# GpSimd's expert blocks 6 to 29 written out, with table columns as indices

### What does this kernel compute?

```python
xn2 = rmsnorm(x, p["ffn_norm_w"]).reshape(B * T, D_MODEL)
y = x + hier_moe(xn2, ...).reshape(B, T, D_MODEL)

def hier_moe(x2d, w_rg, b_rg, w_re, b_re, w_gate, w_up, w_down):   # N tokens, 4 groups of 8 experts
    g_logits = x2d @ w_rg + b_rg;  g_prob = softmax(g_logits);  grp = argmax(g_logits)
    e_in = (x2d @ w_re + b_re).reshape(N, 4, 8)[:, grp]
    top_v, top_i = top_k(e_in, 2)
    top_w = softmax(top_v) * g_prob[grp];  expert_id = grp * 8 + top_i
...
    h = silu(xb @ w_gate[e]) * (xb @ w_up[e])          # w_gate, w_up: 1024 x 512
    y_rows = h @ w_down[e]                             # w_down: 512 x 1024
    return segment_sum(y_rows * row_w, row_tok)        # each token: sum over its 2 experts
```

### What was edited?

Blocks 6 to 29 are issued by straight code in place of a loop, so that every block number is a constant. Their indices are columns of slot_table itself (for x_rows of blocks up to 7, of first_at, which now holds 8 columns), and neither the fields nor the index column are copied first. The three scatters of a block go in the order y_sample, y_prompt, group_rows (before: group_rows, y_prompt, the gather of the next block's residual, y_sample). Blocks 0 to 3 get a row buffer each (two more are added), and their residual gathers are all issued at the start. The scatters of the token facts are issued in three parts with gathers of x_rows between them. VectorE's computation of the facts is cut in two: the first piece (places) stands ahead of the weight splits of block 0's up product, the second (facts) where all of it stood. Blocks 30 and on copy six fields in place of ten.

```diff
@@ -1780,20 +1780,21 @@
...
+        R.order = Own(dve, order_own)
         dve.wait_ge(R.x2_stored, 16 * NR)
+        dve.wait_ge(R.y_begun, 16 * NR)
         dve.tensor_copy(R.own_row, dest[:])
...
-    def facts(dve):
-
-        own = Own(dve, order_own)
-        L = own.link
+    def places(dve):
+
+        L = R.order.link
         dve.wait_ge(R.ordered, 1)
-        own_row, F = R.own_row, R.fact
+        own_row = R.own_row
         high, blk, group, rel, slot, pos, other_pos, other_slot, rel_other, kept, general, early = R.temps
...
         two = lambda ap: ap.rearrange("p (j t) -> p j t", j=2)
-        MAGIC, HOME, OUT = 1.5 * 2.0 ** 23, float(NE * SLOTS), float(SKIP)
+        MAGIC, HOME = 1.5 * 2.0 ** 23, float(NE * SLOTS)
         for j in range(2):
@@ -1815,6 +1816,12 @@
...
         L(dve.scalar_tensor_tensor(R.info_at, slot, float(MAXB), pos, ALU.mult, ALU.add))
+
+    def facts(dve):
+
+        L, F, OUT = R.order.link, R.fact, float(SKIP)
+        high, blk, group, rel, slot, pos, other_pos, other_slot, rel_other, kept, general, early = R.temps
+        two = lambda ap: ap.rearrange("p (j t) -> p j t", j=2)
         apart, linked, y_out, first, y_in, x2_off = R.more_temps
@@ -1844,7 +1851,7 @@
...
         dve.tensor_copy(R.info[:, :, 0:WEIGHT], F[:, :, 0:WEIGHT]).then_inc(R.facts_known, 1)
-    R.facts = facts
+    R.places, R.facts = places, facts
     R.choices_kept = choices_kept
@@ -1930,9 +1937,11 @@
...
         pool.wait_ge(R.x2_stored, 16 * (NT + 1))
+        pool.wait_ge(R.y_begun, 16 * (NT + 1))
         for u in range(2):
             pool.memset(R.xb[u][:], 0.0)
-            pool.memset(R.yb[u][:], 0.0).then_inc(s["cleared"], 1)
+            pool.memset(R.yb[u][:], 0.0)
+            pool.memset(R.first_yb[2 + u][:], 0.0).then_inc(s["cleared"], 1)
         pool.wait_ge(s["cleared"], 2)
@@ -2390,45 +2399,49 @@
...
-        def put(u, n, table, rows):
-
-            return pool.indirect_dma_start(table, at(fields[u][:, n:n + 1]), yb[u][:], None, bounds_check=rows - 1, oob_is_err=False)
-
-        def gather(b, u):
+        def put(u, index, table, rows):
+
+            return pool.indirect_dma_start(table, at(index), yb[u][:], None, bounds_check=rows - 1, oob_is_err=False)
+
+        def column(b, n):
+
+            return table[:, b * INFO + n:b * INFO + n + 1]
+
+        def gather(b):
             pool.wait_ge(s["xT_full"], b - 1)
-            pool.wait_ge(s["xT_full"], 1)
-            pool.tensor_copy(idx[u][:], R.token_of[:, bass.ds(b, 1)]).then_inc(s["idx_ready"], 1)
-            pool.wait_ge(s["idx_ready"], b - 1)
+            get(xb[b % 2][:], a["xh2"], column(b, X_ROW), T).then_inc(xb_loaded[b % 2], 16)
+
+        def first_gather(b):
+
+            pool.wait_ge(s["xT_full"], b - 1)
+            get(xb[b % 2][:], a["xh2"], R.first_at[:, b:b + 1], T).then_inc(xb_loaded[b % 2], 16)
+
+        def first_rest(b):
+
+            get(R.first_yb[b][:], a["x2d"], R.first_at[:, b:b + 1], T).then_inc(first_rest_loaded[b], 16)
+
+        def rows_out(b, u):
+
+            pool.wait_ge(s["y_out"], b + 1)
             pool.sem_inc(s["idx_seen"], 1)
-            get(xb[u][:], a["xh2"], idx[u][:, 0:1], T).then_inc(xb_loaded[u], 16)
-
-        def first_rest(b):
-
-            get(yb[b % 2][:], a["x2d"], R.first_at[:, b:b + 1], T).then_inc(rest_loaded[b % 2], 16)
-
-        def fields_of(b, u):
-
-            pool.tensor_copy(fields[u][:], table[:, bass.ds(b * INFO, INFO)]).then_inc(s["fields_ready"], 1)
-            pool.wait_ge(s["fields_ready"], b - NG + 1)
+            pool.wait_ge(s_stored, 16 * (b - NG))
             pool.sem_inc(s["idx_seen"], 1)
-
-        def rows_out(b, u, between=lambda: None):
-
+            put(u, sample_at[u], ys, TS).then_inc(s_stored, 16)
             pool.wait_ge(y_stored, 16 * (b - NG))
             pool.sem_inc(s["idx_seen"], 1)
-            put(u, Y_ROW, a["y_prompt"][0], TP).then_inc(y_stored, 16)
-            between()
-            pool.wait_ge(s_stored, 16 * (b - NG))
-            pool.sem_inc(s["idx_seen"], 1)
-            put(u, SAMPLE_ROW, ys, TS).then_inc(s_stored, 16)
-
-        def out(b, v, between):
+            put(u, y_at[u], a["y_prompt"][0], TP).then_inc(y_stored, 16)
+
+        def out(b):
             pool.wait_ge(s["y_out"], b + 1)
-            pool.sem_inc(s["idx_seen"], 1)
-            put(v % 2, OWN_ROW, group_rows[v], GROUP).then_inc(rows_stored[v], 16)
-            rows_out(b, v % 2, between)
+            if b > NG:
+                pool.wait_ge(s_stored, 16 * (b - NG))
+                pool.wait_ge(y_stored, 16 * (b - NG))
+            put(b % 2, column(b, SAMPLE_ROW), ys, TS).then_inc(s_stored, 16)
+            put(b % 2, column(b, Y_ROW), a["y_prompt"][0], TP).then_inc(y_stored, 16)
+            if b < NE - NG:
+                put(b % 2, column(b, OWN_ROW), group_rows[b % NG], GROUP).then_inc(rows_stored[b % NG], 16)
@@ -2437,24 +2450,27 @@
...
-        def rest(b, v, q):
-
-            u, w = v % 2, (v + 2) % NG
-            pool.wait_ge(rows_stored[w], 16 * (q + (v >= 2)))
-            pool.sem_inc(s["idx_seen"], 1)
-            pool.wait_ge(rows_stored[v], 16 * q)
-            pool.sem_inc(s["idx_seen"], 1)
-            if not isinstance(b, int) or b > NG + 1:
-                rows_landed(b - 2)
-            fields_of(b, u)
-            get(yb[u][:], group_rows[v], fields[u][:, OTHER_ROW:OTHER_ROW + 1], GROUP).then_inc(rest_loaded[u], 16)
-
-        def residual(v, q):
-
-            u = v % 2
-            pool.wait_ge(rest_loaded[u], 64 * q + 32 * (v // 2) - 16)
-            pool.sem_inc(s["idx_seen"], 1)
-            get(yb[u][:], a["x2d"], fields[u][:, X2_ROW:X2_ROW + 1], T).then_inc(rest_loaded[u], 16)
+        def rest(b):
+
+            pool.wait_ge(rows_stored[b % NG], 16 * (b // NG))
+            if b - 2 < NG:
+                pool.wait_ge(first_rows_stored[b - NG], 16)
+            else:
+                pool.wait_ge(rows_stored[(b - 2) % NG], 16 * ((b - 2) // NG + 1))
+                pool.wait_ge(y_stored, 16 * (b - 1 - NG))
+                pool.wait_ge(s_stored, 16 * (b - 1 - NG))
+            get(yb[b % 2][:], group_rows[b % NG], column(b, OTHER_ROW), GROUP).then_inc(rest_loaded[b % 2], 16)
+
+        def residual(b):
+
+            pool.wait_ge(rest_loaded[b % 2], 32 * (b // 2) - 48)
+            get(yb[b % 2][:], a["x2d"], column(b, X2_ROW), T).then_inc(rest_loaded[b % 2], 16)
+
+        def first_out(b):
+
+            pool.wait_ge(s["y_out"], b + 1)
+            pool.dma_start(group_rows[b][0:SLOTS, :], R.first_yb[b][:]).then_inc(rows_stored[b], 16)
+            pool.dma_start(first_rows[b * SLOTS:(b + 1) * SLOTS, :], R.first_yb[b][:]).then_inc(first_rows_stored[b], 16)
@@ -2465,78 +2481,71 @@
...
         pool.wait_ge(R.x2_stored, 16 * NR)
-        pool.tensor_copy(R.first_at[:], R.token_of[:, 0:NG]).then_inc(s["first_ready"], 1)
+        pool.tensor_copy(R.first_at[:], R.token_of[:, 0:2 * NG]).then_inc(s["first_ready"], 1)
         pool.wait_ge(s["first_ready"], 1)
-        first_rest(0)
-        first_rest(1)
+        for b in range(NG):
+            first_rest(b)
         own = Own(pool, s["extra_own"])
...
         pool.tensor_copy(row[:], iota_i[:]).then_inc(s["row_ready"], 1)
-        gather(2, 0)
+        first_gather(2)
+        first_gather(3)
         pool.wait_ge(R.facts_known, 1)
-        info_rows(range(0, 4))
-        gather(3, 1)
-        info_rows(range(4, NR))
+        info_rows(range(0, 3))
+        first_gather(4)
+        info_rows(range(3, 6))
+        first_gather(5)
+        info_rows(range(6, NR))
+        first_out(0)
+        first_out(1)
+        pool.wait_ge(s["info_stored"], 16 * 2 * NR)
+        pool.dma_start(R.table[:].bitcast(F32), a["slot_info"].rearrange("(s b) c -> s (b c)", b=MAXB)).then_inc(s["table_loaded"], 16)
+        first_gather(6)
+        pool.wait_ge(s["table_loaded"], 16)
+        rest(4)
+        first_out(2)
+        rest(5)
+        residual(4)
+        first_gather(7)
+        first_out(3)
         for b in range(NG):
-            u = b % 2
-            pool.wait_ge(s["y_out"], b + 1)
-            pool.dma_start(group_rows[b][0:SLOTS, :], yb[u][:]).then_inc(rows_stored[b], 16)
-            pool.dma_start(first_rows[b * SLOTS:(b + 1) * SLOTS, :], yb[u][:]).then_inc(first_rows_stored, 16)
-            gather(NG + b, u)
-            if b < 2:
-                pool.wait_ge(rows_stored[b], 16)
-                pool.wait_ge(first_rows_stored, 16 * (b + 1))
-                first_rest(2 + b)
-                if b == 0:
-                    pool.wait_ge(s["info_stored"], 16 * 2 * NR)
-                    pool.dma_start(R.table[:].bitcast(F32), a["slot_info"].rearrange("(s b) c -> s (b c)", b=MAXB)).then_inc(s["table_loaded"], 16)
-                continue
-            pool.wait_ge(first_rows_stored, 16 * (b + 1))
-            if b == 2:
-                pool.wait_ge(s["table_loaded"], 16)
-            else:
-                residual(0, 1)
-            rest(NG + b - 2, b - 2, 1)
```

(69 more changed lines are left out.)

### Where does the old version spend its time?

The page is one execution under the profiler, slowest core; times in us unless marked ns, Lnnn a source line. Parts: engine busy times, 40 slices in busy tenths (PEclk is TensorE's granted clock), DMA queues, the critical chain, the costliest instruction groups (busy, mean ns, idle before and its releaser), DMA issues.

```text
span 1655.1 us, 22143 instructions
## 1 busy us (share of the span) xinstructions
PE 1474.0 (89%) x8070; PEld 1227.4 (74%) x8070; DVE 1019.4 (62%) x1387; ACT 694.2 (42%) x830; POOL 574.0 (35%) x425
## 2 busy tenths in 40 slices
PE   7999999999999989999988798778878888887982
PEld 7999999989999988988865576556656556565651
DVE  4422411466677676766678687667666676776671
ACT  6321121344445433232115465455445455554550
POOL 1500000121111110010025736656656665675563
PEclk9999999999999999999989899998888899898896
DMA  5344667334333276784259899897887898788731
GB/s 180 108 149 149 204 170 96 113 104 139 110 93 103 70 191 186 230 293 179 115 177 343 298 371 355 295 331 262 296 299 273 276 327 313 275 307 310 277 113 36
DMA packets 156586, 352.33 MB, mean 213 GB/s; under 512 B 32097, under 2 KB 110373, under 8 KB 130848
## 3 DMA queue, kind: packets, MB, share of 16 engines
q1 hardware_dynamic: 134744, 322.10, 57.9%
q0 software_dynamic: 21248, 29.21, 5.7%
q10 hardware_dynamic: 536, 0.26, 0.1%
HBM read 308.80 MB, written 87.17 MB: 239 GB/s over the span
## 4 chain that ended last, share of the span: by engine, by line
DMA 20%; POOL 17%; issue 9%; PE 8%; DVE 1%; POOLq 1%; ACT 0%; DVEq 0%
DMA y_sample<-y_rows,slot_fields 12%; POOL slot_fields L2412 10%; DMA y_rows<-group_rows,slot_fields 6%; POOL slot_info L2465 3%; POOL y_rows L2391 1%; POOL y_prompt L2395 1%; PE y_x L2192 1%; PE y_h_up L2192 1%; PE y_x L2194 1%; PE y_h_up L2194 1%; PE y_x L2193 1%; PE y_h_up L2193 1%; PE logits_gate L2207 1%; DVE e_w_lo L2611 1%; DMA y_rows<-x2d,slot_fields 1%
## 5 line engine op out<-in xcount | busy, mean ns | idle before, releaser
L2412 POOL COPY slot_fields<-slot_table 96x10 uint32 (+1 forms) x28 | 164.1, 5860 | 112.8 <-DMA y_sample<-y_rows,slot_fields 104.4
L2611 DVE TENSOR_TENSOR e_w_lo<-mixed,e_w_hi 128x2048 fp32r<-128x2048 f32 x64 | 145.1, 2286 | 14.2 <-ACT e_w_hi L2556 14.2
L2611 DVE TENSOR_TENSOR e_w_lo<-w_out,e_w_hi 128x2048 fp32r<-128x2048 f32 x64 | 143.5, 2280 | 0.0
L2632 DVE SCALAR_TENSOR_TENSOR y_rows<-xt_ey,weight_of_slot,y_rows 96x1024 f32<-96x1024 f32 x32 | 40.9, 1278 | 151.6 <-DMA y_rows<-x2d,slot_fields 124.5
L1018 PE MATMUL gate_banks<-f_hi,wg_hi 128*128 128x364 f32 (+1 forms) x376 | 126.8, 337 | 0.9 <-PEq L186 0.5
L1019 PE MATMUL gate_banks<-f_lo,wg_hi 128*128 128x364 f32 (+1 forms) x376 | 123.5, 328 | 0.0
L2556 ACT CAST e_w_hi<-w_out 128x2048 fp32r<-128x2048 f32 x64 | 122.2, 1909 | 3.0 <-PE y_h_up L2719 1.7
L1020 PE MATMUL gate_banks<-f_hi,wg_lo 128*128 128x364 f32 (+1 forms) x376 | 123.4, 328 | 0.0
L2556 ACT CAST e_w_hi<-mixed 128x2048 fp32r<-128x2048 f32 x62 | 115.3, 1908 | 5.9 <-PE logits_gate L2719 5.0
L2566 ACT CAST e_hT_hi<-y_h_up 128x384 fp32r<-128x384 f32 x32 | 15.3, 479 | 216.2 <-PE y_h_up L2725 216.2
L2739 PE MATMUL xt_ey<-e_w_hi,e_hT_hi 128*96 128x512 f32 x256 | 103.8, 406 | 1.2 <-DVE e_w_lo L2611 1.2
(11 more groups left out here) (663 smaller groups left out, 4132.7 us busy)
## 6 DMA issues: line engine op xcount, KB each, us to landing
w_out<-in_w_down_e SPq DMA_DIRECT2D x64, 1024.0 KB
mixed<-in_w_gate_e SPq DMA_DIRECT2D x32, 1024.0 KB, 9.1
mixed<-in_w_up_e SPq DMA_DIRECT2D x32, 1024.0 KB
w_gate<-in_w_gate_e SPq DMA_DIRECT2D x32, 1024.0 KB
w_up<-in_w_up_e SPq DMA_DIRECT2D x32, 1024.0 KB
group_rows<-zeros SPq DMA_DIRECT2D x8, 1536.0 KB, 13.9
proj<-mixed SPq DMA_DIRECT2D x8, 1408.0 KB, 5.6
w_ring<-in_w_in SPq DMA_DIRECT2D x7, 1408.0 KB
```

The costliest lines, as they stand in the source:

```text
L2412: pool.tensor_copy(fields[u][:], table[:, bass.ds(b * INFO, INFO)]).then_inc(s["fields_ready"], 1)
L2611: dve.tensor_tensor(lo(i, u, j), raw(i, u, j), hi(i, step, j).bitcast(F32), ALU.subtract).then_inc(lo_ready[i], 1)
```

### How long did it take before?

| | before |
|---|---|
| time, median of 3 runs | 1661.66 us (1658.34 to 1663.04) |
| profiled execution: time, span | 1656.82 us, 1655.1 us |
| granted TensorE clock, mean | 0.943 |
| PE, DVE, ACT, POOL busy | 1474.0, 1019.4, 694.2, 574.0 us |
| GpSimd's copies of the fields (L2412) | 28, 164.1 us together, mean 5860 ns |
| VectorE's 32 sums (L2632) | 40.9 us busy, start at 907.1 to 1644.3 us |

### What was predicted before the run?

The prediction took GpSimd's own chain to set the pace from block 6 on. Blocks 77 us, earlier gathers perhaps 5, less 1 or 2 of added cost: 80 us off 1661.7, so 1580 us, range 1550 to 1618.

### What happened to the run time?

Change in run time: -5.2%.

The changed kernel took 1576.28 us, median of 4 runs (1572.1 to 1587.29), beside 1662.35 us of the kernel before in 4 runs: ratio 0.9475, 95% interval 0.9395 to 0.9555, 86 us less. The profiled execution spans 1570.4 us.

What follows compares the result with a forecast made beforehand.

Steps and rivals of the forecast that it cites:

- What bound the kernel: From block 6 on, GpSimd's own chain sets the pace, 24.7 us between sample stores; VectorE waits 5 us a block.
- What the change takes out of the chain: Blocks 6 to 29: fields copy with its wait (7.1 us) and index copy with its wait (about 1.1 us) go.
- one clause: Blocks 6 to 29: puts are ordered so that nothing stands between a block's rows and their landing; no size given.
- The chain per row buffer: GpSimd: 4 us puts, 9 us landing, 6.5 us gather, 6.5 us residual, some 27 us for two blocks; no longer binds.
- What a block costs afterwards: 20.5 us a block instead of some 24, DMA engines not full throughout; 3.5 us times about 22 blocks, 77 us.
- The start: Earlier gathers around 940 us may give 5 us; memsets, added wait and the facts' first piece cost 1 or 2.
- The strongest counter-case: Full DMA engines delay landings, own rows put last hold every rest gather, chain grows: 1670 us; slower given 0.03.

### Why the prediction came out right, and where its steps missed

The prediction of 1580 us was met to 4 us (1576.28), but that closely only by luck: it put the gain of the blocks too high and that of the start too low, and it booked the copies as the cause where the order was the larger part.

**What bound the kernel: right.** The prediction said that GpSimd's chain of store landing, fields copy, gather and residual set the pace at some 24 us a block. The trace before shows 24.2 us a block with the DMA engines at 0.84 of their time and VectorE waiting 5 us a block. When one gather in GpSimd's order was moved and nothing else, 71 us went, and the copy fell from a median of 6.4 us to 0.2.

**What the change takes out of the chain: half right.** It booked 7.1 us for the fields copy and 1.1 us for the index copy as removed work, and gave the order of the scatters one clause, that nothing then stands between a block's rows and their landing. The clause doesn't describe the changed kernel: there the scatter of the rows to group_rows comes last and is issued 9.2 us after the first of the three (1141.31 and 1150.49 us). The main cause of the measured outcome is the order in which GpSimd issues a block's transfers: the residual gather of the next block, which must wait for another landing, now comes behind the scatters. The kernel before, with only the residual gather moved behind the three scatters and all its copies kept, took 1590.7 us beside 1661.6 us, 71 us less out of the 86 of the whole change. From the group_rows gather of block 4 to that of block 29 it took 543.3 us, the changed kernel 543.0, the kernel before 613.0. The changed kernel with the copies put back took 1579.6 us, within the noise of 1576.3 us. With the old order and the copies both back it took 1652.3 us, and with the old order back but no copies 1602.9 us. So the copies are worth 49 us in the old order and about 3 us, which is inside the noise, in the new one; the order is worth 73 us with copies and 27 us without. The two overlap and can't be added: taking the copies out without the new order would have brought 49 of these 76 us.

**Why: the copy was never 6 us of work.** A copy of 96x10 words took 0.19 us when VectorE was idle and a median of 6.4 us in the kernel before, where it started in VectorE's run of weight splits (the subtractions that make the low parts of the weights) behind a sum. It then ended with the run. In the kernel before, GpSimd and then VectorE:
```profile
1067.69 6.22 POOL L2412 COPY slot_fields<-slot_table 96x10 uint32 x1 [5.99 <-DMA y_sample<-y_rows,slot_fields]
```
```profile
1066.70 2.28 DVE L2611 TENSOR_TENSOR e_w_lo<-w_gate,e_w_hi 128x2048 fp32r<-128x2048 f32 x1
1068.90 0.55 DVE L2620 TENSOR_TENSOR e_hT_lo<-y_h_up,e_hT_hi 128x384 fp32r<-128x384 f32 x1
1069.37 4.48 DVE L2611 TENSOR_TENSOR e_w_lo<-w_out,e_w_hi 128x2048 fp32r<-128x2048 f32 x2
```
The copy ends at 1073.91 us and the run at 1073.85, and each of the 23 copies between 1040 and 1580 us ends within 0.1 us behind such a run. The old order brought this about in every one of these blocks, as the residual gather, whose landing starts the sum and the run, and the y_sample scatter, whose landing starts the copy, were issued one right behind the other. The wait stood in series with the gather of the next rows: landing, 6 us, gather, landing. In the changed kernel the wait has not gone: the y_sample scatter, first behind the sum, is busy for 7.5 to 7.7 us in 15 of 25 blocks. It runs while the next rows are already being gathered, and the blocks are faster by it. With the old order back and no copies, the gather of the next rows was the one held, 5.7 us in the mean and still in series, but it had landed 9.9 us after its start, where copy, wait and gather took 13.1 us in the old order with the copies. This 3.2 us is the nearest that the traces show to the 2 us a block (49 us over 24 blocks) that the copies cost there. That order also makes GpSimd wait for a gather's landing ahead of the residual gather and the store behind it, 32.9 us in 400 us of span in that run and 0.7 us in the changed kernel. How much of the order's gain is this wait and how much the held instruction was not measured apart. The Trainium skill, SBUF — State Buffer, section "Who interferes with whom", says that a VectorE instruction with two SBUF inputs contends with a GpSimd instruction that reads SBUF; its section "Summary: rules for kernel authors" adds that the one issued second blocks until the first finishes. The splits have two SBUF inputs, and the trace agrees for the copy (0.19 against 6.4 us), except that the copy was held through three splits and not through one. The section "Who interferes with whom" also infers that such an instruction does not stall a DMA whose descriptors GpSimd generates; here the indirect scatters, whose indices lie in SBUF, are held for as long as the copy was (7.6 us against 0.93 us for the next one), and the measurement decides. No run here took the splits away, so the shared port is the page's explanation and not shown here; the runs show that the time goes with the overlap, whichever instruction is in it.

**The chain per row buffer: the size was off, and the conclusion is not shown.** The prediction took 4 us of puts, 9 us to land and 6.5 us for each gather, 27 us for two blocks, and said that the chain no longer binds. Measured: 10 us from the first scatter to the issue of the residual gather (1141.31 to 1151.71 us), and medians of 8 to 10 us for each landing in 1100 to 1500 us. An estimate from these rows (sum and hand-over 2.1 us, 9.2 to the issue of the last scatter, 8.7 to its landing, 0.8, 9.9 and 9.6 for the two gathers) is 40 us, beside the 42.4 us that two blocks took, and VectorE still waited 66.3 us for residual gathers in 480 us of span.

**What a block costs afterwards: sized 0.7 us too low.** The forecast was 20.5 us with the DMA engines nearly full. Measured were 21.2 us with the DMA engines at 0.97 of their time and the clock at 0.94. From block 8 to block 29 the gain is 57 us, 2.7 us a block, and from block 4 to block 29 it is 70 us, where the forecast had 3.5 us a block and 77 us. That full DMA engines are the limit was not shown.

**The start: sized too low.** The forecast was 5 us less 1 or 2. The group_rows gather of block 4 came 14.7 us earlier, and the changed kernel is 14 us faster than the kernel before with one gather moved, whose 25 blocks take as long. With only the new start and the written-out blocks (old order, copies in) the kernel was 12 us faster (4 to 28), though in its profiled execution the head start was gone by block 29 (1582.9 us in place of 1583.0). In 900 to 960 us TensorE ran 274 instructions in place of 209, at a clock of 1.00 in place of 0.89: that fits blocks 0 to 3 no longer waiting for a row buffer to be stored before the next residual is gathered into it, but the parts of the new start were not run apart. The facts' first piece ahead of the splits brought GpSimd its facts at 885.8 us in place of 886.9.

**The strongest counter-case** was that own rows put last would hold every gather and that landings would get longer. Both are seen, 42.2 us of waits for the group_rows landing and landings of 8 to 10 us, but they cost less than the new order gave.

**What is open.** Besides the split of the order's gain above, whether a block of 21.2 us is now bound by the DMA engines or by GpSimd's order is not settled. Issuing the residual gather ahead of the scatters cut VectorE's wait for it to 23 us in 400 us of span, but delayed the token rows so that TensorE waited 60 us for them, and cost 39 us.

A correction to the description of the change: blocks 30 and on copy five fields in place of ten (96x5 in the trace), not six.

### What carries over to other kernels?

When a small instruction looks long in a profile, look at what the other engines do in the same microseconds before booking its time as removable: removed, its wait goes over to the next instruction in that place. In an engine's queue, issue last what has to wait for another transfer's landing, and put what others wait for, the stores that free a buffer, ahead of it; here moving one gather behind one scatter gave 71 us of the 86, and moving it ahead of all three in the changed kernel cost 39. Test such a change one edit at a time from both ends, since two parts that break the same chain don't add.

### What did the runs show of the hardware?

- A GpSimd copy of 96x10 words from SBUF to SBUF takes 0.19 us with no VectorE instruction beside it (14 of 23 in the changed kernel with the copies put back), 0.8 to 1.4 us when it starts in a VectorE subtraction of 128x2048 words with both inputs in SBUF (the other 9), and 5.2 to 8.2 us when it starts in the run of three such subtractions behind a sum (20 copies of the kernel before, 1020 to 1520 us). An indirect scatter issued in that run takes 7.5 to 7.7 us, against 0.93 us for the next one.
- The run of three subtractions (2.28 us each), with a 0.55 us instruction between the first and the second, held GpSimd without a break in 15 of 25 blocks of the changed kernel. In eight other blocks the scatter took 2.8 to 3.5 us, in six of them with a pause of VectorE behind the first subtraction and in two without. And the residual gather issued at 1151.71 us, in a pair of subtractions without a gap (1151.15 to 1155.65 us), took 2.59 us: it was not held through the second. What decides this is open.
- Written out with constants in place of a loop with registers, GpSimd's blocks were not faster by themselves: 24.7 us a block against 24.2, with order and copies as before.
- The group_rows gather took a median of 5.6 us to land at a DMA share of 0.83 (old order, copies back) and 9.9 us at 0.97 (the changed kernel). The runs also differ in what is issued around it, and the x_rows gather rose only from 9.8 to 11.2 us, so that the load alone makes the difference is not shown.
